# A decoder layer in phases, rebuilt as one causal pipeline over 512-token chunks

**Profiler page.** One profiled execution on the slowest core, in us unless ns is written; L12 is line 12 of the kernel. 1 busy time (PEld: TensorE's weight loads), 2 busy tenths in 40 slices (PEclk: granted clock), 3 DMA queues, 4 the chain that ended last, 5 costly groups with the idle time before them and its releaser, 6 DMA issues.

```text
span 3381.4 us, 59189 instructions; the slowest of 8 cores (3362.1 to 3381.4 us)
## 1 busy us (share of the span) xinstructions
PE 2415.9 (71%) x14428; PEld 1201.6 (36%) x14704; DVE 1432.4 (42%) x3146; ACT 1981.2 (59%) x4420; POOL 792.0 (23%) x1469
## 2 busy tenths in 40 slices
PE   4876666566657988787748766665666578889877
PEld 2433333344433433333324333333444334333333
DVE  4432222232216575757434322222221265747574
ACT  3469999866654443434234799997666443434342
POOL 2023222323222131212110232323232231312121
PEclk9999989899978999999969999998998889987999
DMA  5100000000049463535251000000000584535352
GB/s 118 51 15 2 1 1 2 1 1 1 1 105 151 88 106 75 106 82 93 58 119 45 15 2 2 2 2 1 1 2 1 118 145 93 100 69 102 81 92 63
DMA packets 49717, 178.64 MB, mean 53 GB/s; under 512 B 5872, under 2 KB 6896, under 8 KB 49392
## 3 DMA queue, kind: packets, MB, share of 16 engines
q0 software_dynamic: 33408, 119.29, 21.3%
q1 hardware_dynamic: 15984, 55.53, 4.8%
HBM read 277.30 MB, written 16.78 MB: 87 GB/s over the span
## 4 chain that ended last, share of the span: by engine, by line
PE 42%; ACT 20%; issue 14%; DVE 11%; DMA 6%; POOL 5%; ACTq 1%; another core or an unknown queue 1%; DVEq 1%; POOLq 0%; SPq 0%
PE pb L625 10%; PE pb L614 8%; ACT arena L729 5%; ACT arena L771 4%; PE pb L495 4%; DMA arena<-w_up 3%; ACT arena L806 3%; ACT arena L721 3%; PE pb L560 3%; PE pb L501 3%; PE pb L470 3%; DVE arena L1009 2%; DVE arena L1010 2%; POOL arena L1066 2%; PE pb L601 2%
## 5 line engine op out<-in xcount | busy, mean ns | idle before, releaser
L614 PE MATMUL pb<-arena 128*128 128x512 bf16 x2760 | 658.7, 393 | 117.2 <-DMA arena<-w_up 104.7
L833 DVE TENSOR_TENSOR arena<-arena 128x512 bf16<-128x512 bf16 (+6 forms) x972 | 299.6, 325 | 728.6 <-PE pb L501 477.4
L495 PE MATMUL pb<-arena,cbf_sb 128*128 128x512 bf16 (+3 forms) x624 | 228.7, 366 | 324.7 <-POOL arena L1066 227.0
L614 PEld LDWEIGHTS pb<-arena 128*128 128x128 bf16 x2816 | 273.3, 100 | 500.5 <-issue 248.0
L771 ACT ACTIVATE arena<-pb 128x512 bf16<-128x512 f32 (+3 forms) x640 | 316.1, 531 | 114.5 <-PE pb L574 68.0
L729 ACT ACTIVATE arena<-arena 128x512 bf16<-128x512 f32 (+3 forms) x640 | 373.6, 584 | 0.0
L625 PE MATMUL pb<-arena 128*128 128x512 bf16 x1376 | 326.4, 397 | 59.1 <-POOL arena L1113 57.3
L736 ACT ACTIVATE arena<-pb 128x512 bf16<-128x512 f32 (+3 forms) x640 | 347.2, 543 | 27.4 <-PE pb L501 15.7
L721 ACT ACTIVATE arena<-pb 128x512 f32<-128x512 f32 (+3 forms) x640 | 349.6, 547 | 12.0 <-PE pb L487 10.0
L806 ACT ACTIVATE arena<-pb,cw_sb 128x512 f32<-128x512 f32 x352 | 263.7, 770 | 145.6 <-PE pb L614 144.2
L1113 POOL TENSOR_TENSOR arena<-arena 128x512 bf16<-128x512 bf16 x176 | 203.3, 1155 | 442.1 <-DVE arena L1014 356.5
(11 more groups left out here) (119 smaller groups left out, 3150.9 us busy)
## 6 DMA issues: line engine op xcount, KB each, us to landing
arena<-w_up POOLq DMA_DIRECT2D x176, 512.0 KB, 5.9
arena<-x SPq DMA_DIRECT2D x64, 512.0 KB, 4.5
out<-arena SPq DMA_DIRECT2D x32, 512.0 KB, 2.9
arena<-w_down POOLq DMA_DIRECT2D x22, 512.0 KB, 44.1
arena<-w_in POOLq DMA_DIRECT2D x16, 552.0 KB, 23.7
arena<-w_out POOLq DMA_DIRECT2D x8, 512.0 KB, 17.7
arena<-w_uq POOLq DMA_DIRECT2D x6, 192.0 KB, 5.6
arena<-g_mix SPq DMA_DIRECT2D x2, 512.0 KB, 5.5
```

What stands on the lines that cost most here:

```text
L495: ins = pe.matmul(p[:, 0:n], lhsT=ntri, rhs=spt[:, 0:n], start=False, stop=not two, skip_group_check=True)
L614: ins = pe.matmul(p[:], lhsT=wup[gg % 3][:, kc, part * 128:(part + 1) * 128], rhs=h2T[:, kc, :], start=(kc == 0), stop=(kc == 7))
```

**Timings so far.**

- time, median of 3 runs: 3405.34 us (3383.14 to 3473.43)
- the profiled execution: 3382.97 us, span 3381.4 us on the slowest core
- PE busy: 2415.9 us (71%)
- ACT busy: 1981.2 us (59%)
- DVE busy: 1432.4 us (42%)
- POOL busy: 792.0 us (23%)
- DMA, cast while loading (q0): 119.29 MB
- DMA, plain (q1): 55.53 MB

**Reference program.**

```python
p = rmsnorm(x, g_mix) @ w_in                   # q_sb, k_sb, v_sb, c_q, c_kv, k_rope
o_sb = stick_breaking_attention(q_sb, k_sb, v_sb)   # 8 heads x 64, strictly causal:
#   A[t,s] = sigmoid(z_ts) * prod_{s<j<t} (1 - sigmoid(z_tj))
q  = rmsnorm(c_q, g_cq) @ w_uq                 # 8 heads x (64 + 32 rotary)
kv = rmsnorm(c_kv, g_ckv) @ w_ukv
o_mla = mla_attention(q, kv, k_rope)           # 8 heads, causal softmax
o = concat([rmsnorm(o_sb), rmsnorm(o_mla)])
x = x + o @ w_out
u = causal_depthwise_conv(rmsnorm(x, g_ffn) @ w_up, conv_w, conv_b)   # width 3, 5632 channels
gate, val = split(u)
x = x + (silu(gate) * val) @ w_down
return rmsnorm(x, g_final)
```

**Change tried.** The loop over phases becomes one list of work items, `ORDER`, over 8 units (2 sequences x 4 chunks of 512 tokens), which all five engines' programs walk. While unit u is in SB attention, the items of the MLA projection of u, the down projection of u-2, the input projection of u+1 and the output projection of u-1 are merged into its ticks; while u is in MLA attention, the up projection and convolution of u-1 are. The merge is by estimated cost.

```diff
+    COST = {"tr": 480, "c": 2240, "ctr": 300, "qk": 1720, "v": 1760, "mA": 920, "mC": 480, "otr": 480,
+            "op": 1760, "htr": 480, "ug": 1720, "uv": 1720, "dn": 2400}
...
+    def woven(xs, ys):
+        def placed(items, cost):
+            total = sum(cost) or 1
+            at, out = 0, []
+            for it, c in zip(items, cost):
+                out.append(((at + c / 2) / total, it))
+                at += c
+            return out
+        px = placed(xs, [it[3] for it in xs])
+        py = placed(ys, [COST.get(it[0], 1) for it in ys])
+        return [it for _, it in sorted(px + py, key=lambda p: p[0])]
...
+    for u in range(NU):
+        ys = [("xload", u + 1, 0), ("xload", u + 1, 1)] if u + 1 < NU else []
+        ys += y_mp(u)
+        if u >= 2:
+            ys += y_down(u - 2)
+        p1 = y_p1(u + 1) if u + 1 < NU else []
...
+        ys += p1[:cut] + xl + p1[cut:]
+        if u >= 1:
+            ys += y_pro(u - 1)
+        ORDER += woven(x_sb(u), ys)
+        ORDER += woven(x_ml(u), y_up(u - 1) if u >= 1 else [])
+    ORDER += y_down(NU - 2) if NU >= 2 else []
+    ORDER += [("xl", NU - 1, i) for i in range(4)] + y_pro(NU - 1) + y_up(NU - 1) + y_down(NU - 1)
```

```diff
+    def ybank(key, takers=1):
+        nonlocal ny
+        bk.use(key, 5 + ny % 3, takers)
+        ny += 1
```

```diff
+    nc = bass.Bass("TRN2", target_bir_lowering=False, dynamic_dma_scratch_size=2048)
...
+        def pool_program(pool):
+            def convert(group, dst, src):
+                pool.dma_start(out=dst, in_=src).then_inc(w_ready[group], 16)
+
+            convert("c", bin_d[0:384, :], win_d[0:384, :])
+            convert("qk", bin_d[384:896, :], win_d[384:896, :])
+            convert("v", bin_d[896:1152, :], win_d[896:1152, :])
...
+            convert("uq", buq_d[:, :], wuq_d[:, :])
+            convert("ukv", bukv_d[:, :], wukv_d[:, :])
+            convert("out", bout_d[:, :], wout_d[:, :])
+            convert("up", bup_d[:, :], wup_d[:, :])
+            convert("dn", bdn_d[:, :], wdn_d[:, :])
+            pool.wait_ge(k_cbf, 16)
+            for it in ORDER:
...
+                        pool.tensor_tensor(out=sp_sb[g % 3][:, 0:128], in0=sp_sb[g % 3][:, 0:128], in1=mstrict, op=ALU.mult).then_inc(d_spm)
```

```diff
-                            act.activation(out=sg[us], in_=cg[us], func=AF.Silu).then_inc(d_sg)
+                    act.activation(out=th[i % 2], in_=cg[i % 2], func=AF.Tanh, scale=0.5).then_inc(d_th)
...
+                    dve.scalar_tensor_tensor(out=cg[s], in0=th[s], scalar=1.0, in1=cg[s], op0=ALU.add, op1=ALU.mult).then_inc(d_sg)
...
+            def rstd(dst, mid, src):
+                own.settle(act.activation(out=mid, in_=src, func=AF.Ln, bias=EPS))
+                return act.activation(out=dst, in_=mid, func=AF.Exp, scale=-0.5)
```

More of the change, by code:

```diff
@@ L26, with __init__ @@
 PI_SAFE = 3.1415925
+WSLOTS = 4
+WCOLS = 11 * 256
 class Arena:
[L32 to L35, removed]
+    def __init__(self, ap, limit):
+        self.ap, self.off, self.limit = ap, 0, limit
     def take(self, shape, dt):
@@ L67, in use, with __init__, add @@
         self.at[key] = (bank, before, self.filled[bank], self.taken[bank])
+class Tally:
+    def __init__(self):
+        self.n, self.at = 0, {}
+    def add(self, key):
+        self.n += 1
+        self.at[key] = self.n
 def build_program(S, NSEQ):
@@ L95, in build_program @@
     out_d = nc.dram_tensor("out", [NSEQ, S, D], F32, kind="ExternalOutput").ap()
[L97 to L125, removed]
-        return st
@@ L166, in build_program @@
[L166 to L202, removed]
-    bk = Banks()
[L205 to L222, removed]
-            if s0 is not None:
-                bk.use((b, "z", s0), s0 % 4)
-            if s2 is not None:
[L226 to L255, removed]
-                bk.use((b, "dn", tb, 0), (i % 2) * 2)
-                bk.use((b, "dn", tb, 1), (i % 2) * 2 + 1)
@@ new lines, in build_program, with sb_pieces @@
+    bin_d = scratch("b_in", [9 * 128, 2048])
+    buq_d = scratch("b_uq", [128, 3 * 768])
+    bukv_d = scratch("b_ukv", [128, 2 * 1024])
+    bout_d = scratch("b_out", [4 * 128, 2048])
+    bup_d = scratch("b_up", [NJ * 128, 2048])
+    bdn_d = scratch("b_dn", [8 * 128, WCOLS])
+    ksb_d = scratch("k_sb", [NSEQ, 4, 128, S])
+    vsb_d = scratch("v_sb", [NSEQ, 4, 128, NB * 128])
+    kml_d = scratch("k_ml", [NSEQ, 8, 96, S])
+    vml_d = scratch("v_ml", [NSEQ, 8, 128, NB * 65])
+    def sb_pieces(T):
+        return [(pair, hh, kb, max(0, (kb - 4 * T) * 128))
+                for pair in range(4) for kb in range(4 * T + 3, -1, -1) for hh in range(2)]
@@ new lines, in ml_pieces, with lags, y_p1 @@
+    def ml_pieces(T):
+        return [(h, kb, max(0, (kb - 4 * T) * 128)) for h in range(8) for kb in range(4 * T + 3, -1, -1)]
+    SBP = [sb_pieces(T) for T in range(NT)]
+    MLP = [ml_pieces(T) for T in range(NT)]
+    def lags(t, n, k):
+        return [t - lag if 0 <= t - lag < n else None for lag in range(k)]
+    COST = {"tr": 480, "c": 2240, "ctr": 300, "qk": 1720, "v": 1760, "mA": 920, "mC": 480, "otr": 480,
+            "op": 1760, "htr": 480, "ug": 1720, "uv": 1720, "dn": 2400}
+    def y_p1(u):
+        st = [("norm", u, 0), ("xload", u, 2), ("norm", u, 1), ("xload", u, 3), ("tr", u, 0), ("norm", u, 2),
+              ("tr", u, 1), ("norm", u, 3), ("tr", u, 2)]
+        if u == 0:
+            st.append(("tab", 0, 0))
+        st += [("c", u, 0), ("tr", u, 3), ("c", u, 1), ("ctr", u, 0), ("c", u, 2), ("ctr", u, 1), ("c", u, 3),
+               ("ctr", u, 2), ("qk", u, 4), ("ctr", u, 3), ("qk", u, 5), ("krope", u, 0), ("qk", u, 6), ("qk", u, 7),
+               ("kstore", u, 0)]
+        st += [("qk", u, oc) for oc in range(4)]
+        st += [("v", u, i) for i in range(4)] + [("vstore", u, 0)]
+        return st
@@ new lines, in y_mp, with y_pro @@
+    def y_mp(u):
+        st = []
+        for t in range(8 + 2):
+            if 0 <= t - 1 < 8:
+                st.append(("mB", u, t - 1))
+            if 0 <= t - 2 < 8:
+                st.append(("mC", u, t - 2))
+            if t < 8:
+                st.append(("mA", u, t))
+        return st + [("mstore", u, 0)]
+    def y_pro(u):
+        st = [("on", u, 0), ("on", u, 1), ("otr", u, 0), ("on", u, 2), ("otr", u, 1), ("on", u, 3), ("otr", u, 2),
+              ("otr", u, 3)]
+        st += [("op", u, i) for i in range(5)]
+        st += [("hn", u, 0), ("op", u, 5), ("hn", u, 1), ("htr", u, 0), ("op", u, 6), ("hn", u, 2), ("htr", u, 1),
+               ("op", u, 7), ("hn", u, 3), ("htr", u, 2), ("htr", u, 3)]
+        return st
@@ new lines, in y_up, with y_down @@
+    def y_up(u):
+        st = [("hc", u, 0)] if u % NT else []
+        for j in range(NJ + 1):
+            if j < NJ:
+                st.append(("ug", u, j))
+            if j:
+                st.append(("cv", u, j - 1))
+            if j < NJ:
+                st += [("uv", u, j), ("cg", u, j)]
+            if j:
+                st.append(("gt", u, j - 1))
+        return st
+    def y_down(u):
+        st = [("dn", u, i) for i in range(12)]
+        st += [("dn", u, 12), ("dn", u, 13), ("en", u, 0), ("dn", u, 14), ("en", u, 1), ("dn", u, 15), ("en", u, 2),
+               ("en", u, 3)]
+        return st
@@ new lines, in woven, with x_sb @@
+    def woven(xs, ys):
[9 more added lines that the diff above has]
+        return [it for _, it in sorted(px + py, key=lambda p: p[0])]
+    def x_sb(u):
+        p = SBP[u % NT]
+        return [("sb", u, t, 1.0 - p[min(t, len(p) - 1)][3] / 800) for t in range(len(p) + 4)]
@@ new lines, in x_ml @@
+    def x_ml(u):
+        p = MLP[u % NT]
+        return [("ml", u, t, 1.0 - p[min(t, len(p) - 1)][2] / 800) for t in range(len(p) + 2)]
+    ORDER = [("xload", 0, 0), ("xload", 0, 1)] + y_p1(0)
+    for u in range(NU):
[4 more added lines that the diff above has]
+        p1 = y_p1(u + 1) if u + 1 < NU else []
+        xl = [("xl", u - 1, i) for i in range(4)] if u >= 1 else []
+        cut = p1.index(("c", u + 1, 3)) + 1 if p1 else 0
+        ys += p1[:cut] + xl + p1[cut:]
[3 more added lines that the diff above has]
+        ORDER += woven(x_ml(u), y_up(u - 1) if u >= 1 else [])
@@ new lines, in build_program @@
+    ORDER += y_down(NU - 2) if NU >= 2 else []
+    ORDER += [("xl", NU - 1, i) for i in range(4)] + y_pro(NU - 1) + y_up(NU - 1) + y_down(NU - 1)
+    bk = Banks()
+    xseq, sp_c, spm_c, am_c, lks_c, lkz_c, kcp_c, xn_c, gt_c, lin_c, hal_c = (Tally() for _ in range(11))
+    xn_slot, xn_before = {}, {}
+    xn_ring = []
+    TRN = {"norm": "tr", "on": "otr", "hn": "htr"}
+    slab_no, slab_end, slab_src = {}, [], []
+    sb_no, sb_list = {}, []
+    a_no, a_list = {}, []
+    kv_no, kv_end = {}, []
@@ new lines, in build_program, with slab @@
+    ny = 0
+    def ybank(key, takers=1):
+        nonlocal ny
+        bk.use(key, 5 + ny % 3, takers)
+        ny += 1
+    def slab(item, group, row, end):
+        slab_no.setdefault(item, []).append(len(slab_end))
+        slab_end.append(end)
```

(249 more changed lines are left out.)

1473 lines of the change are left out of this document (738 added, 735 removed).

**Effect.** Run time went up by 9.7%.

The change made the kernel slower: 3733.17 us (median of 4; 3713.66 to 3910.85) against 3413.09 us, ratio 1.0969 with a 95% interval of 1.0838 to 1.11. The profiled execution has a span of 3712.0 us on core 4.

The account below looks back on a forecast made before the run. With phases overlapped, TensorE (2416 us of work) was to be the floor. Woven stages 2400 us, start about 150 and tail about 200 gave 2750; 100 for a late start made 2850 us, range 2600 to 3130.

Parts of the forecast that it names:

- Each woven stage at 12 to 15% above its busier engine: Merged attention and dense stages: each takes 12 to 15% more than its busier engine's time, some 2400 us for all.
- That the work stays and the waits are what can be won: Whole span: TensorE has 2416 us of work, ScalarE 1981; overlapping the phases has up to 965 us to win.
- Start: Unwoven beginning of the kernel: about 150 us, plus 100 us put in for attention possibly beginning late.
- Woven: All merged attention and dense stages together: some 2400 us.
- Tail: Unwoven down, output, up and down projection of the last units: about 200 us.
- The late start: First unit's attention: some 200 us late if GpSimd is held issuing weight casts; even odds, 100 us in the sum.
- The 330 to 430 us for the casts: Weight casts ahead of GpSimd's masks: 50 MB at 118 to 151 GB/s takes 330 to 430 us.
- The way to a slower kernel: In-order list, three PSUM banks: late norm or eviction stops attention; with added loads, about 3500 us; slower given 0.10.

**Why the prediction was wrong.**

The main cause of the measured outcome is the order of TensorE's list in the woven stick-breaking stages. A tick, one step of the attention pipeline, has a score matmul, whose result goes through Exp and Ln on ScalarE, and a cumulative matmul, which needs the Ln of the piece before. Each woven dense item stands between one tick's matmuls and the next tick's score. So ScalarE's Exp waits for the score (232.5 us in all), and the cumulative matmul of the next tick waits for the Ln behind it, or for the mask on it (577.5 us). With the score matmul alone moved ahead of the dense item the kernel took 3428 us instead of 3714, and the eight stages 1871 us instead of 2159. That move recovers 286 of the 320 us that the change had lost; timed beside the kernel before (3379 us) it is still 1.5% slower.

Waits at this matmul aren't new. In the kernel before, TensorE waited there for the mask and for the Ln (us in total, times, longest):

```profile
PE pb L495 <- POOL arena L1066: 227.0, 238, 4.0
...
PE pb L495 <- ACT arena L729: 92.7, 213, 0.9
```

- **"Each woven stage at 12 to 15% above its busier engine": the step that failed.** Taking the larger of TensorE and ScalarE in each window, the stick-breaking stages add up to 1430 us of busier engine and took 2159, 51% above it; the MLA stages of units 0 to 6 add up to 677 and took 813, 20% above. At 13.5% the first would have taken 1623 us, 536 fewer. With all dense items put ahead of the attention ticks, with no weave, the stick-breaking stages of units 1 to 7 took 1994 us, and woven 2005: there the weave hid nothing. I had taken the idle time of the old attention phase (TensorE busy 344 of 530 us) as free for dense work without following one tick. In the old kernel TensorE also waited at the cumulative matmul, as the lines above show, but ScalarE was nearly full then (460 of 530 us). A wait that costs nothing beside a full engine becomes a link of the loop once another item stands between its two ends.
- **That the work stays and the waits are what can be won: right, and it cut the other way.** TensorE has 2451 us of work after and 2416 before, ScalarE 1980 and 1981. Nearly all of the 320 us are waits.
- **The sum, term by term.** Start: 250 us forecast (150, and 100 as half of a risk), 318 measured. Woven: 2400 forecast, 3117 measured (318 to 3435). Tail: 200 forecast, 277 measured (3435 to 3712). The woven term holds 717 of the 862 us by which the profiled span exceeds 2850.
- **The late start: near in size by luck, wrong in the mechanism.** The prediction gave even odds to GpSimd being held while it issues the casts, which would make attention some 200 us late. It came 168 us after the 150 allowed, but GpSimd was busy for 14.7 us of the first 318; the DMA engines were what was held, and ScalarE waited up to 136 us for one x block. The 330 to 430 us for the casts came from dividing 50 MB of float32 weights by a rate that the trace counts in bf16 bytes written: it counts 25.23 MB for the casts, and that of w_down, issued with the others at the start, landed after 229 us. With the casts paced the first score came at 152.7 us instead of 318.5, and the time fell from 3714 to 3599 us, by 116.
- **MLA stages: nearer, and the only ones in which the weave paid.** With TensorE 83% busy they took 787 us for units 1 to 6, and 974 without the weave.
- **The way to a slower kernel was named, at 0.10, and its time (3500 us) was too low.** It had a late norm or eviction stop attention, in one list walked in order with three PSUM banks for the woven work. The longest waits are of that kind: 16.0 us at the cumulative matmul while ScalarE's list stood before a norm whose x block hadn't landed. But these are few (24 waits there are longer than 3 us, 120 of the 578 us), and the three banks weren't the main limit: the run that moved only TensorE's order kept them, and ScalarE's list, and gained 286 us. Without the weave at all the kernel took 3888 us, so the weave as built hides 174 us of the dense work. With order and casts both mended it took 3325.66 us, 0.985 of the kernel before: even then far from 2850.

What stays open: with the score first, the stick-breaking stages still take 1871 us where the busier engines sum to 1369. 302 us of waits at the cumulative matmul remain, and ScalarE's second Exp now waits 179 us for matmuls that stand behind the dense item. Part of the ticks kept the old order: by the run's list, some 130 stretches of dense work still stand right before a score, of about 410 in the change. ScalarE's own woven items weren't moved in any run, and the granted clock there is still 0.81 to 0.92. How much falls to each wasn't measured apart. That a longer lag (the cumulative matmul one tick later, with a fifth bank for scores) would take away the rest wasn't tried.

**What to carry to other kernels.**

In a pipeline that runs across two in-order engines, woven work hides little where an end of the loop stands behind the woven item; here it hid nothing in the attention stages until the order was changed. Issue what the other engine needs next, then the long item, then what needs its answer. Before pricing a weave by busy shares, follow one tick on both engines and count each wait that was harmless because the other engine was full. A cast of all the weights at the start must leave the DMA queues open for the first inputs: with those brought in first, and most of the casts in pieces later, this kernel gained 116 us.

**What the runs showed of the hardware that was not expected.**

- Casts from memory to memory, 25.23 MB written, kept the DMA engines near 100% busy for the first 186 us (two windows of 93 us at shares 0.99 and 1.01, 122 and 115 GB/s for all traffic) and 68% busy in the next 93; ScalarE waited up to 136 us for a plain load beside them.
- Halving the columns of a matmul cost nothing per column: the down projection's 2816 matmuls of 256 columns took 335.3 us, 119 ns each, and before, 512 columns took 326.4 us for the 1376 on record, 237 ns each.
- The granted clock was 0.76 to 0.88 in the stick-breaking stages and 0.93 to 0.97 in six of the seven MLA stages; over the span it went from 0.917 before to 0.878, and back to 0.903 with the score first. Of the two levels, 1.2 and 2.4 GHz, the broken rhythm spends more time at the lower one: in the eight stages the same matmuls were busy 1407 us in one order, at 0.76 to 0.88, and 1316 us in the other, at 0.81 to 0.92.
